# Hybrid attention block on eight cores: the first head group's query products move to the bank of the turned index queries and start directly behind the first index products

**Profiler page.** One profiled execution on the slowest core, in us unless ns is written; L12 is line 12 of the kernel. 1 busy time (PEld: TensorE's weight loads), 2 busy tenths in 40 slices (PEclk: granted clock), 3 DMA queues, 4 the chain that ended last, 5 costly groups with the idle time before them and its releaser, 6 DMA issues.

```text
span 178.2 us, 2395 instructions; the slowest of 8 cores (169.9 to 178.2 us)
## 1 busy us (share of the span) xinstructions
PE 166.8 (94%) x896; PEld 125.9 (71%) x896; DVE 111.3 (62%) x213; ACT 73.6 (41%) x119; POOL 27.6 (15%) x35
## 2 busy tenths in 40 slices
PE   7978999999999999986998999999999999999970
PEld 4668987888888886654664886667888866579640
DVE  0446489999999870108952799669999332162042
ACT  2574175444455519129347546405111161544020
POOL 6600010010000350000007205004910000000001
PEclk9996599999999999998799999999999999999996
DMA  3899999999998434942199544489763049993001
GB/s 103 204 349 222 347 327 339 329 345 337 336 338 291 152 118 122 349 150 88 11 280 416 237 123 165 183 214 372 263 215 111 6 130 300 390 405 74 4 0 59
DMA packets 10252, 39.24 MB, mean 220 GB/s; under 512 B 1153, under 2 KB 1153, under 8 KB 9346
## 3 DMA queue, kind: packets, MB, share of 16 engines
q1 hardware_dynamic: 10242, 39.10, 66.4%
HBM read 38.83 MB, written 0.26 MB: 219 GB/s over the span
## 4 chain that ended last, share of the span: by engine, by line
PE 43%; issue 26%; DMA 15%; POOL 5%; ACT 4%; DVE 4%; SPq 1%; POOLq 0%; DVEq 0%; ACTq 0%
PE bank L953 18%; PE bank L1010 11%; DMA raw<-w_units 10%; POOL w_lo L401 5%; DMA x_all<-x_in 5%; PE bank L986 4%; PE bank L961 3%; PE bank L902 2%; ACT w_hi L421 2%; PE bank L916 2%; DVE mod_in L635 1%; DVE sq L666 1%; ACT h_hi L451 1%; PE bank L926 1%; DVE w_lo L651 1%
## 5 line engine op out<-in xcount | busy, mean ns | idle before, releaser
L1010 PE MATMUL bank<-w_lo,h_hi 128*128 128x512 f32 x64 | 26.7, 417 | 2.7 <-DVE w_lo L651 2.3
L1010 PE MATMUL bank<-w_hi,h_hi 128*128 128x512 f32 x64 | 25.7, 402 | 0.0
L1010 PE MATMUL bank<-w_hi,h_lo 128*128 128x512 f32 x64 | 25.6, 400 | 0.0
L401 POOL TENSOR_TENSOR w_lo<-raw,w_hi 128x1024 fp32r<-128x1024 f32 x7 | 17.6, 2519 | 51.1 <-ACT w_hi L421 51.1
L421 ACT ACTIVATE w_hi<-raw 128x1024 fp32r<-128x1024 f32 x16 | 16.8, 1052 | 14.1 <-DMA raw<-w_units 14.0
L635 DVE CUSTOM_DVE_ANT_0 mod_in<-mod_in,c_act,x_all 128x1024 f32<-128x1024 f32 x16 | 19.9, 1276 | 0.0
L986 PE MATMUL bank<-raw,h_own 128*64 128x256 f32 x160 | 19.3, 386 | 0.0
L1010 PEld LDWEIGHTS bank<-w_lo,h_hi 128*128 128x128 f32 x64 | 12.3, 192 | 8.9 <-DVE w_lo L651 3.1
L651 DVE TENSOR_TENSOR w_lo<-raw,w_hi 128x1024 fp32r<-128x1024 f32 x10 | 12.2, 1221 | 8.5 <-ACT w_hi L421 7.6
L986 PEld LDWEIGHTS bank<-raw,h_own 128*64 128x64 f32 x160 | 10.7, 138 | 7.2 <-issue 2.4
L902 PE MATMUL bank<-ones 128*128 128x128 f32 x66 | 13.7, 383 | 2.2 <-ACT sq L429 1.2
(11 more groups left out here) (139 smaller groups left out, 249.2 us busy)
## 6 DMA issues: line engine op xcount, KB each, us to landing
raw<-w_units SPq DMA_DIRECT2D x40, 512.0 KB, 7.3
mod_in<-mod_t SPq DMA_DIRECT2D x7, 1024.0 KB, 15.8
raw<-gate_t SPq DMA_DIRECT2D x8, 512.0 KB, 5.6
raw_late<-w_units SPq DMA_DIRECT2D x4, 512.0 KB, 9.6
x_all<-x_in SPq DMA_DIRECT2D x2, 512.0 KB, 8.9
mod_in<-mod_t SPq DMA_DIRECT2D x2, 512.0 KB, 11.5
x_all<-x_in SPq DMA_DIRECT2D x1, 544.0 KB, 5.5
x_all<-x_in SPq DMA_DIRECT2D x2, 256.0 KB, 9.6
```

The costliest lines, as they stand in the source:

```text
L401: g.tensor_tensor(lo_of(w), raw_of("w", w), hi_of(w).bitcast(F32), ALU.subtract).then_inc(s_wlp, 1)
L1010: ins = t_.matmul(bank[j][:, :], h[:, kk, j * P:(j + 1) * P], src[:, k * SEQ:(k + 1) * SEQ], start=(kk == 0 and n == 0), stop=(kk == KC - ...
```

**Old kernel.**

- time, median of 3 runs: 178.68 us
- the profiled execution: 180.01 us, span of its slowest core (7) 178.2 us
- spans of cores 0 to 7: 176.4, 170.1, 169.9, 174.4, 170.1, 176.3, 170.3, 178.2 us
- busy share: TensorE matmul, VectorE, ScalarE, GpSimd: 94%, 62%, 41%, 15%
- transfers: 39.24 MB, 220 GB/s over the span

**Task.**

```python
h = _rmsnorm(x, norm_gain) * (1.0 + scale) + shift          # shift, scale, gate = c_act @ w_mod + b_mod
proj = h @ w_in
(q_a, k_a, v_a, f_logit, g_a, q_b, k_b, v_b, q_i, k_i, w_i, g_b) = split(proj)
# fox: 8 heads, logits + cum_f[t] - cum_f[s], cum_f = cumsum(log_sigmoid(f_logit + b_forget))
y_a = fox_attention(q_a, k_a, v_a, log_f) * silu(g_a)
# dsa: index_score[t, s] = sum_h w_i[t, h] * relu(q_i[t, h] . k_i[s]); the 128 best keys of each query are attended
y_b = dsa_attention(q_b, k_b, v_b, q_i, k_i, w_i) * silu(g_b)
x = x + gate * (concat([y_a, y_b]) @ w_out)
return _rmsnorm(x, final_gain)
```

**Modification.** The group `qa` sums in bank 6 in place of bank 4. Bank 6 held the turned index queries, which `queries(0)` has read before the first index products start, so `own_unit(1, 0)` now waits for that and no longer for two accumulations. The first two units of `qa` stand directly behind the first index products, ahead of the first value tile of (`v0`, 1); the tile (`v0`, 1, token tile 0) moves behind the second index products. On VectorE the third gate sum, which stood ahead of the forget sums, moves behind the fourth accumulation.

```diff
         groups = ["qi", "qa", "qb", "ga", "gb"]
         C_BANK, R_BANK = 4, 6
-        pj_bank = [4, 4, 4, 4, 1]
+        pj_bank = [4, 6, 4, 4, 1]
         idx_bank = [5, 4, 5, 7]
...
             accumulate(1)
             gate_sum(0)
             gate_sum(1)
-            gate_sum(2)
             forget()
             accumulate(2)
             accumulate(3)
+            gate_sum(2)
             mask_logits(0)
...
                     elif n == 1:
-                        pe.wait_ge(s_ia, 2)
+                        pe.wait_ge(s_qry, 1)
...
             index(0)
-            value_tile(0, 1, 2)
-            value_tile(0, 1, 0)
             own_unit(1, 0)
             own_unit(1, 1)
+            value_tile(0, 1, 2)
             own_unit(1, 2)
             own_unit(1, 3)
             index(1)
+            value_tile(0, 1, 0)
             value_tile(0, 1, 1)
             own_transpose(1)
             value_tile(0, 1, 3)
```

**Predicted.** TensorE was taken to bound the kernel behind the change. Terms of 1.9, 1.6 and 0.6 us gave 4.1 us on core 7, but with another core then slowest the time falls about 2.2 us, to 176.5 us, range 174.8 to 178.6.

**Outcome.** The edit saved 1.0% of the run time.

The changed kernel takes 176.91 us (median of 4 runs) against 179.13 us before on the same chip; the ratio is 0.9895, with a 95% interval of 0.9847 to 0.9943. On another chip it later took 175.88 us (median of 12) against 178.11 us, ratio 0.9778 (0.9715 to 0.9842). Medians hold all runs; ratios leave out runs of a slower state and those over 1.5% above the kernel's fastest, which on the second chip leaves three of the change's twelve, so that 0.9778 is more favourable than the quotient of the medians, 0.9875. By the medians the time fell by 2.2 us, or 1.2%, on either chip.

The account below looks back on a forecast made before the run.

Parts of the forecast that it names:

- The sum by cores: Gains per core: 4.1 us on core 7, about 1.3 to 1.9 us on cores 0 and 5; time falls about 2.2 us.
- The term: TensorE's wait for the second value unit, core 7: two own units shrink 2.29 us to about 0.4, gaining 1.9 us.
- That bank 6 is free in time: At the first own units: bank 6 is free when the index products start, so the units can fill the wait.
- The clock: Core 7 behind the wait: full clock instead of 0.64 for 4.48 us, giving back up to 1.6 us.
- the sum of 4.1 us: Core 7: 1.9 us of filled wait, 1.6 us of clock and 0.6 us of later waits.
- another core to become the slowest: Cores 0 and 5, only 2 us behind core 7 in span, gain less, so the slowest core becomes another one.
- Cores 0 and 5, put at 1.3 to 1.9 us: Gain on cores 0 and 5, about 1.3 to 1.9 us; core 5's wait is only 0.98 us, without a clock drop.
- The 0.6 us: TensorE's later waits of 0.26 and 0.36 us should go, as the third value unit lands earlier from buffers freed sooner.
- the strongest way to no gain: TensorE waits at first logits for forget sums and accumulations, and a slow core's clock drops elsewhere; then about 179.5 us.
- The gate sum: On VectorE: moving the third gate sum takes 1.3 us off the way to the first logits, which would otherwise wait.
- the step from cores to the time: Another core becomes slowest, so time falls about 2.2 us; most should reach the end, since TensorE has no gap later.

Follow-up runs that it names:

- the second profile of the change: The changed kernel unaltered, run again on another chip beside the kernel with GpSimd's added wait; 175.88 us against 178.11 us before, ratio 0.9778.

**Why the prediction was right, and which sizes were off.**

The prediction was 176.5 us with a range of 174.8 to 178.6 us; 176.91 us was measured against 179.13 us before, and 175.88 us against 178.11 us on a second chip: 2.2 us less on either. The main cause is that two units of own-query work now fill TensorE's wait for a late weight unit: with TensorE's old order put back the kernel took 178.12 us against 178.24 for the kernel before, and the gain was gone. The sum by cores that led to the number failed on core 7.

**The main cause: two own units fill TensorE's wait for the second value unit.** The prediction said that two query units (`own_unit`), moved ahead of the value tiles, would run while the second unit of value weights is still being made ready. This step held. Before, all eight cores waited there, 0.98 to 2.29 us; after, six of eight did not, and the other two waited 0.33 and 1.32 us. With TensorE's old order put back, and the new bank and the moved gate sum kept, the waits came back (0.75 to 2.55 us) and the kernel took 178.12 us, ratio 0.9992 (0.9957 to 1.0027) to the kernel before: the whole gain hangs on the order, and the bank and the gate sum's move, each taken back below, are what lets the order pay. The term was put at 1.9 us on core 7. The traces give up to 1.6 us: where the unit is what the core waits for, the first logits (the first attention products) come 10.78 us behind its arrival before, and 9.14 us after. The median over the cores from the index weights' product, just ahead of the changed stretch, to the end fell by 1.3 us, from 101.6 to 100.3.

**The bank.** The two units can run there only if their sums have a free bank. That bank 6 is free in time held: the units start 0.07 us before the modelled end of the last index product. With the group put back in bank 4 and the new order kept, TensorE waited 2.6 to 4.8 us for the second accumulation, and the kernel took 179.73 us against 178.24, ratio 1.0066 (1.0021 to 1.0112).

**The clock.** Expected was the full clock behind the filled wait, worth up to 1.6 us on core 7. Before, core 7's first logits came 2.0 us later than its unit's arrival explains, so there was about that much to gain, and behind the filled wait the clock is now full. The prediction took that as lasting, and core 7 fell to a granted clock of 0.56 behind a new wait at the first logits, some 10 us later. With TensorE's old order put back, three of five cores that waited 2.26 to 2.55 us ran at 0.62 to 0.68 behind it and two at 1.00. In these traces no core that waited 1.91 us or less for this unit showed a drop; so shorter waits should help the slowest cores most. The longest stretch from the index weights' product to the end on any core was 104.8 us before and 105.4 us with the old order, and 102.0 us in the second profile of the change; in the first one it was 104.3 us, on core 7 with its new wait.

**The failed step: on core 7 the sum of 4.1 us.** The prediction added 1.9 us of filled wait, 1.6 us of clock and 0.6 us of shorter later waits, and expected another core to become the slowest. Core 7 stayed the slowest in the profiled execution. Of the 3.0 us by which its span fell, 2.5 us came ahead of the changed stretch and are not the change's; the stretch itself fell by 0.5 us. Cores 0 and 5, put at 1.3 to 1.9 us, gained 0.9 and 1.6 us in the stretch. The 0.6 us were misread in part: 0.26 us of them was a wait for ScalarE's copy of the turned queries (`q_t`) and not for the third unit of value weights, and from the first logits to the end the median core gained only 0.1 us. On core 7 the earlier transfer of that unit moved GpSimd's part in splitting it (the remainder) onto VectorE's forget sums. The subtraction of 8 rows took 2.90 us instead of 0.69, since GpSimd had begun 0.04 us earlier; TensorE waited 2.40 us at the first logits and then lost clock. This is the path that the prediction named as the strongest way to no gain, a wait for the forget sums with a clock drop behind it; the collision as its cause was not foreseen, and it came on one core of eight. On core 0 of the same execution VectorE was first by 0.20 us: the subtraction took 0.69 us, and GpSimd's split 2.75 us instead of 2.39 (its timeline, VectorE and GpSimd):

```profile
83.59 0.69 DVE L730 TENSOR_TENSOR bias_f<-f_cum,bias_f 8x512 fp32r<-8x512 f32 x1
83.79 2.75 POOL L401 TENSOR_TENSOR w_lo<-raw,w_hi 128x1024 fp32r<-128x1024 f32 x1 [20.13 <-ACT w_hi L421]
84.31 1.62 DVE L791 SCALAR_TENSOR_TENSOR idx_acc<-bank,w_col,idx_acc 128x512 f32<-128x512 f32 x2
```

With GpSimd made to wait for the forget rows, the subtraction took 0.69 us on all sixteen cores looked at. The Trainium skill, "SBUF — State Buffer", section "Who interferes with whom", says that a VectorE instruction with two inputs in SBUF and a GpSimd instruction that reads SBUF exclude each other for the length of the one that began first, and that an instruction with one such input outside the two-port modes is free of this. By that rule, the traces agree: the subtraction waits or makes GpSimd wait, and the accumulations, which read one input from PSUM, keep their 1.62 us for two beside GpSimd. The cast of the same 8 rows has one input in SBUF and waited too (2.43 to 2.57 us instead of 0.42, with the third gate sum put back ahead of it); whether it ran in a two-port mode no run here shows.

**The gate sum.** The change also moves VectorE's third gate sum out of the way of the first logits. The prediction said in passing that they would otherwise wait, and priced it at the 1.3 us of the sum itself. Put back ahead of the forget sums it costs far more: the delayed cast and subtraction meet GpSimd's split on all eight cores, TensorE waits 2.58 to 5.01 us, and the kernel takes 181.33 us against 178.24, ratio 1.0153 (1.0068 to 1.0238). Without the gate sum's move the change would have been a loss.

**The weakest part** was the step from cores to the time. It took the order of the cores from one execution, but a core's arrival at the changed stretch differs by more than the change brings: among the cores of one execution from 68.1 to 75.1 us before and from 68.0 to 74.1 us after, and on core 0 from 68.8 to 74.0 us between two executions of the changed kernel. That the forecast of 2.2 us met the measured 2.2 us so closely is therefore in part luck. What stays open is whether the collision costs time in ordinary executions; with GpSimd's wait added the kernel took 174.91 us and without it 175.88 us on one chip, with ratios of 0.9846 and 0.9778 to the kernel before, whose intervals overlap.

**What to carry to other kernels.**

Work whose data are already there can fill an engine's wait for a late transfer, but look which shared buffer holds it back: here the same order lost 0.7% with the old bank and won 1.1 to 1.2% with the new one. Freeing a buffer earlier also moves the work of every engine behind the transfer, so check what those instructions will then run beside, above all GpSimd and VectorE. And where cores differ, count from a point ahead of the change on each core; the span of the slowest mixes in what the change never touched.

**What the runs showed of the hardware.**

A VectorE instruction on 8 partitions, 0.42 or 0.69 us alone, takes 2.4 to 2.9 us if a GpSimd subtraction on 128x1024 began 0.04 to 0.71 us before it; with VectorE first by 0.20 us, it keeps its time and GpSimd's instruction takes 2.75 us instead of 2.39. The gate sum (two SBUF inputs) took 1.28 us alone and up to 2.29 us beside GpSimd. Idle times of 2.3 to 3.2 us on TensorE were followed by a low granted clock on some cores and by the full one on others, in the same execution.
